# Attention bias added in place in the PSUM score bank, with no SBUF buffers for the biased scores

**Profiler page.** The page is one execution under the profiler, slowest core; times in us unless marked ns, Lnnn a source line. Parts: engine busy times, 40 slices in busy tenths (PEclk is TensorE's granted clock), DMA queues, the critical chain, the costliest instruction groups (busy, mean ns, idle before and its releaser), DMA issues.

```text
span 2970.8 us, 52961 instructions; the slowest of 8 cores (2956.7 to 2970.8 us)
## 1 busy us (share of the span) xinstructions
PE 2514.7 (85%) x16804; PEld 1481.4 (50%) x16804; DVE 1452.2 (49%) x2974; ACT 1147.7 (39%) x1846; POOL 966.7 (33%) x1510
## 2 busy tenths in 40 slices
PE   6869999999932466765988888987999999999998
PEld 6745555555510244444766666763444444444443
DVE  0014666666643455553233333335787755555552
ACT  0015777777632222222222222224556543333331
POOL 0002111111122456563333333234444444333333
PEclk9769999999955678877999999998999999999999
DMA  9653333332179655544255533326944522222222
GB/s 218 181 194 113 97 94 94 94 94 79 48 147 227 180 125 130 135 119 114 65 135 132 132 94 86 96 83 130 169 71 68 102 70 85 84 90 91 91 75 80
DMA packets 391474, 335.00 MB, mean 113 GB/s; under 512 B 193698, under 2 KB 336290, under 8 KB 390692
## 3 DMA queue, kind: packets, MB, share of 16 engines
q1 hardware_dynamic: 354324, 295.44, 35.9%
q0 software_dynamic: 36880, 36.18, 8.9%
HBM read 261.57 MB, written 106.18 MB: 124 GB/s over the span
## 4 chain that ended last, share of the span: by engine, by line
PE 72%; DMA 9%; DVE 8%; issue 4%; POOL 4%; ACT 2%; SPq 0%; DVEq 0%; POOLq 0%; ACTq 0%
PE psum_all L1529 19%; PE psum_all L1545 11%; PE psum_all L710 9%; PE psum_all L1285 4%; PE psum_all L1289 4%; PE psum_all L1307 4%; PE psum_all L705 4%; PE psum_all L1298 3%; DMA t_V<-vr 3%; PE psum_all L418 3%; PE psum_all L754 3%; DMA t_wa<-w_ada 2%; PE psum_all L1294 2%; DVE t_S L1138 2%; PE psum_all L771 2%
## 5 line engine op out<-in xcount | busy, mean ns | idle before, releaser
L1565 ACT ACTIVATE t_ct<-psum_all,sb_cst 128x512 f32<-128x512 f32 x352 | 272.0, 777 | 241.3 <-PE psum_all L1529 240.4
L1598 DVE SCALAR_TENSOR_TENSOR t_ct<-psum_all,sb_cst,t_ct 128x512 f32<-128x512 f32 x352 | 260.9, 747 | 125.9 <-ACT t_ct L1565 125.8
L710 PE MATMUL psum_all<-t_w,t_hx 128*128 128x512 bf16 x1344 | 318.4, 381 | 0.0
L1529 PE MATMUL psum_all<-t_h2b,t_wu 128*128 128x512 bf16 x1408 | 305.9, 380 | 13.2 <-DMA t_h2b<-hx2T 13.2
L1529 PE MATMUL psum_all<-t_h2b,t4n_wu 128*128 128x512 bf16 x1408 | 305.0, 379 | 0.0
L1669 POOL TENSOR_TENSOR t_hT<-t_ct 128x512 bf16<-128x512 f32 (+1 forms) x176 | 192.1, 1091 | 296.6 <-ACT t_ct L1571 295.7
L1605 DVE SCALAR_TENSOR_TENSOR t_ct<-psum_all,sb_cst,t_ct 128x512 f32<-128x512 f32 x352 | 246.6, 743 | 0.0
L626 ACT ACTIVATE t_PT<-t_T 128x512 bf16<-128x512 f32 x312 | 187.7, 628 | 124.9 <-DVE t_T L850 123.0
L850 DVE TENSOR_TENSOR t_T<-psum_all,t_btab 128x512 f32<-128x512 f32 x308 | 197.7, 683 | 72.9 <-PE psum_all L754 72.2
L1529 PEld LDWEIGHTS psum_all<-t_h2b,t_wu 128*128 128x128 bf16 x1408 | 138.0, 98 | 180.9 <-issue 16.2
L1529 PEld LDWEIGHTS psum_all<-t_h2b,t4n_wu 128*128 128x128 bf16 x1408 | 137.7, 98 | 166.2
(11 more groups left out here) (149 smaller groups left out, 4227.4 us busy)
## 6 DMA issues: line engine op xcount, KB each, us to landing
t_xt<-x SPq DMA_DIRECT2D x64, 512.0 KB, 4.2
t_wa<-w_ada SPq DMA_DIRECT2D x12, 2048.0 KB, 12.1
t_V<-vr SPq DMA_DIRECT2D x67, 256.0 KB, 5.2
x<-t_x SPq DMA_DIRECT2D x32, 512.0 KB, 5.3
t_h2b<-hx2T SPq DMA_DIRECT2D x16, 1024.0 KB, 11.9
t_x1b<-x SPq DMA_DIRECT2D x32, 512.0 KB, 4.4
y<-t_x SPq DMA_DIRECT2D x31, 512.0 KB, 2.9
t_oTb<-oT SPq DMA_DIRECT2D x16, 768.0 KB, 7.0
```

The lines of the kernel that those rows point to most:

```text
L710: i = w.e.matmul(pb[:, :], hx[:, ko, i_ * 128:(i_ + 1) * 128], w1[:, ko, c0:c0 + 512], start=(ko == 0), stop=(ko == 7))
L1529: i = w.e.matmul(banks[UP_BANKS[u % 6]][:, 0:FB], wu[:, k, part * 1408 + fp * 128:part * 1408 + (fp + 1) * 128], h2b_r[q % 2][:, k, :], st ...
L1565: w.e.activation(ct_all[:, F % 3, part, 2:FB + 2], banks[UP_BANKS[u % 6]][:, 0:FB], AF.Identity, scale=cw[:, fch, 0:1], bias=cbias[:, fch: ...
L1598: w.e.scalar_tensor_tensor(ct[:, 1:FB + 1], pu[:, 0:FB], cw[:, fch, 1:2], ct[:, 1:FB + 1], ALU.mult, ALU.add).then_inc(S5["v_c1"].sem, 1)
```

**Timings so far.**

| what | before |
|---|---|
| time, median of 3 runs (lowest to highest) | 2973.89 us (2968.45 to 2974.03) |
| the profiled execution: its time, its span on the slowest core | 2972.56 us, 2970.8 us |
| busy over the whole span: PE, DVE, ACT, POOL | 85%, 49%, 39%, 33% |
| line 850 (bias add), x308 | 197.7 us, mean 683 ns |
| line 626 (exponential) from `t_T`, x312 | 187.7 us, mean 628 ns |

**Reference program.**

```python
def _na_latent(q, k, v, kc, vc, rpb):
    ...
        bias = rpb[:, dr[None, :, None], dc[:, None, :]]
        s_loc = jnp.einsum('bhqd,bhiqjd->bhqij', q_row, k_win) + bias[None]
        s_loc = s_loc.reshape(b, h, w, kh * kw)
        s_ctx = jnp.einsum('bhqd,bhcd->bhqc', q_row, kc)
        p = jax.nn.softmax(jnp.concatenate([s_loc, s_ctx], axis=-1).astype(jnp.float32), axis=-1).astype(v.dtype)
        ...
        return (jnp.einsum('bhqij,bhiqjd->bhqd', p_loc, v_win)
                + jnp.einsum('bhqc,bhcd->bhqd', p_ctx, vc))
```

**Patch.** VectorE writes the biased scores back to the PSUM bank that it reads; ScalarE takes the exponential from that bank for all pairs; the score product waits for the exponential of unit u-3 in all cases; the buffers `t_T` and the waits for them are gone.

```diff
-        T_all = T("t_T", [128, 4, 512], F32)
...
     def act1_P(w, p):
...
             if kt < 32:
                 w.wait_ge(S1["v_T"], loc_nth[u] + 1)
-                src = T_all[:, loc_nth[u] % 4, :]
             else:
                 w.wait_ge(S1["p_S"], u + 1)
-                src = banks[u % 3][:, :]
-            w.e.activation(PT_all[:, u % 4, :], src, AF.Exp).then_inc(S1["a_P"].sem, 1)
+            w.e.activation(PT_all[:, u % 4, :], banks[u % 3][:, :], AF.Exp).then_inc(S1["a_P"].sem, 1)
...
     def pe1_S(w, p):
         qt, kt, first, last = pairs[p]
         for u in (2 * p, 2 * p + 1):
-            if u >= 3:
-                if u - 3 in loc_nth:
-                    w.wait_ge(S1["v_T"], loc_nth[u - 3] + 1)
-                else:
-                    w.wait_ge(S1["a_P"], u - 2)
+            w.wait_ge(S1["a_P"], u - 2)
...
     def dve1_T(w, p):
...
-            il = loc_nth[u]
-            if il >= 4:
-                w.wait_ge(S1["a_P"], loc_unit[il - 4] + 1)
             w.wait_ge(S1["p_S"], u + 1)
             Sv = banks[u % 3][:, :].rearrange("p (h r q) -> p h r q", h=4, r=2)
-            Tv = T_all[:, il % 4, :].rearrange("p (h r q) -> p h r q", h=4, r=2)
             if e1 == e0 + 1:
-                w.e.tensor_tensor(Tv, Sv, btab[:, e0:e0 + 2, g:8:2, :].rearrange("p e h q -> p h e q"), ALU.add
+                w.e.tensor_tensor(Sv, Sv, btab[:, e0:e0 + 2, g:8:2, :].rearrange("p e h q -> p h e q"), ALU.add
                                   ).then_inc(S1["v_T"].sem, 1)
             else:
-                w.e.tensor_tensor(Tv[:, :, 0, :], Sv[:, :, 0, :], btab[:, e0, g:8:2, :], ALU.add)
-                w.e.tensor_tensor(Tv[:, :, 1, :], Sv[:, :, 1, :], btab[:, e1, g:8:2, :], ALU.add
+                w.e.tensor_tensor(Sv[:, :, 0, :], Sv[:, :, 0, :], btab[:, e0, g:8:2, :], ALU.add)
+                w.e.tensor_tensor(Sv[:, :, 1, :], Sv[:, :, 1, :], btab[:, e1, g:8:2, :], ALU.add
                                   ).then_inc(S1["v_T"].sem, 1)
```

More of the change, by code:

```diff
@@ L493, in build @@
                 loc_nth[2 * p + g] = len(loc_nth)
-    loc_unit = {il: u for u, il in loc_nth.items()}
     x_tiles = [32, 33] + list(range(32))
```

**Predicted.** TensorE was taken to bound the first stage, so its waits for a score bank count. Added waits of 16, 4 and 5 us, minus 3 us, made +22 us and a forecast of 2996 us, range 2982 to 3014.

**Effect.** The edit cost 0.87% of the run time.

| what | before | after |
|---|---|---|
| time, median | 2974.03 us (5 runs) | 3000.09 us (2995.58 to 3007.36, 5 runs) |
| ratio after to before, 95% interval | | 1.0087 (1.0060 to 1.0114) |
| last transpose of the first stage starts, core 7 | 836.32 us | 864.96 us |
| from the first score product to that transpose, median of the eight cores (lowest to highest) | 567.1 us (566.7 to 567.4) | 595.4 us (595.1 to 595.8) |
| TensorE's waits ahead of the score products, core 7, 215 us to the end of the stage | 13.5 us in 26 places | 43.9 us in 52 places |

The kernel is slower by 0.87%, some 26 us. In some executions of a program on all eight cores one die runs at a lower clock and takes longer; the ratios here leave those executions out.

A forecast was written before the change was run, and what follows sets the result against it.

The forecast's parts named there:

- the sum of +22 us: First stage: 16 us, 4 us and 5 us more waiting, minus 3 us, giving 22 us more kernel time.
- TensorE bounds the stage and neither of the other engines gains from less work: First stage, to about 835 us: TensorE busy 96.94 of 100 us, so its waits for a score bank count.
- The add costs about the same with its output in PSUM: VectorE's add in the first stage: still one pass of 512 columns, about 683 ns.
- 0.6 us more at each of some 26 places where VectorE is late and TensorE waits already, 16 us: First-stage slots with scalings or rotary products before the add: the later bank release adds 16 us of TensorE waits.
- Another 4 us in slots that had had a little slack, behind the rotary products: Rotary slots of the first stage, with a little slack before: 4 us more in total.
- 5 us in the last three query tiles, where no projection covers the chain: First stage's end: product, add, exponential uncovered, some 13 local pairs at 0.4 us each, 5 us more.
- 3 us taken off for stalls that let VectorE catch up: First stage: TensorE's stalls give VectorE time to catch up, 3 us less.
- Later stages start behind a barrier and keep the delay: After the first stage: later stages begin behind a barrier, so the +22 us stays.
- The strongest way to the other side: First stage: earlier add end and shorter ScalarE reads shrink late slots, about 2966 us; faster by over 0.2%: chance 0.07.

**Why the prediction was right.**

The main cause of the 26 us is the later release of one PSUM bank. With three score banks and two units to a pair, the next pair's score product goes into the bank of the first unit of the pair before. Formerly the add freed that bank by copying the scores out; with the add in place it is free only when the exponential has read it, 0.70 us later in the slot measured. TensorE sets the time in this stage, so what it waits is lost: its waits ahead of the score products rose from 13.5 to 43.9 us on the core looked at, and the stretch from the first score product to the last transpose of the stage grew from 567.1 to 595.4 us, by 28.2 us, with less than 1 us between the eight cores. Shown on the chip: with the later wait alone, and add and exponential still through SBUF, the kernel took 1.0099 times as long (1.0076 to 1.0122), the waits were 45.5 us and the stretch 599.3 us; with the in-place add on each pair's first unit alone, 1.0080 times, and the stretch was 595.9 us; on its second unit alone, 2978.09 and 2980.36 us against 2979.22, with the waits unchanged at 13.5 us and the stretch at 567.0 us.

The forecast was 2996 us and the measured median 3000.09. The mechanism was the one forecast, but the sum of +22 us came near partly by luck: one of its terms had the right size for another reason, and one failed.

Point by point, with the prediction's terms:

- TensorE bounds the stage and neither of the other engines gains from less work: right. The exponential became 29 ns shorter (628 to 599 ns) on ScalarE, and nothing came of it.
- The add costs about the same with its output in PSUM: right, 693 ns against 683.
- 0.6 us more at each of some 26 places where VectorE is late and TensorE waits already, 16 us: right. There are 23 such places in each of the two kernels, all before a score product with context keys, where VectorE's scaling of new tokens stands ahead of the add (the rotary products, named beside it, had cost no wait before). Their waits went from 12.0 us to 27.8 us (17 of 1.01 or 1.02 us, 6 of 1.76), 15.8 us more, which is 0.69 us each.
- Another 4 us in slots that had had a little slack, behind the rotary products: the size was right by luck, 15 new waits of 0.15 to 0.36 us, 4.0 us together. Only three of them, 0.5 us, are behind the rotary products alone. In the other 12, 3.5 us, the exponential was held up on ScalarE by the normalisation of new tokens, the squares in six and the scaling in six, each over 1 us; the rows below show one (start, duration, engine, line, operation, wait before it): the scaling, the exponentials behind it, and the score product that waits for the first of them. An exponential of a local pair that is late on ScalarE had cost TensorE nothing at the score bank while the add freed it; the change ties the score product to ScalarE's other work too.

```profile
334.60 1.17 ACT L611 ACTIVATE t_xn<-t_xt,sb_smalls 128x1024 bf16<-128x1024 f32 x1
...
335.65 1.10 ACT L622 ACTIVATE t_PT<-psum_all 128x512 bf16<-128x512 f32 x2
...
336.41 0.40 PE L746 MATMUL psum_all<-t_qring,t_kring 64*128 64x128 bf16 x8 [0.34 <-ACT t_PT L622]
```

- 5 us in the last three query tiles, where no projection covers the chain: a little low. From the last projection group to the end of the stage it took 36.1 us before (800.83 to 836.90) and 42.2 us after (823.34 to 865.54), 6.1 us more. In a row of local pairs there, one pair follows the other after 2.22 us instead of 1.67, as the two pairs of rows behind this list show, of the kernel before and then of the kernel after. The waits there rose by more than that, 10.6 us ahead of the score products, since those ahead of the product with V fell from 5.2 to 2.6 us: part of the new wait took the place of an old one.
- 3 us taken off for stalls that let VectorE catch up: this term failed, and is the largest part of what the sum lacked. The late places repeat in every block at the same points, and between them VectorE had already been on time; a block of 512 tokens grew by 77.95 - 74.17 = 3.78 us, its waits by 5.46 - 2.00 = 3.46 us, with nothing given back. The other 0.32 us a block is in TensorE's busy time (72.17 to 72.49 us), which the forecast did not have; why it grew was not looked into. The three grown terms make 15.8 + 4.0 + 6.1 = 25.9 of the stretch's 28.2 us, and this about makes up the rest.
- Later stages start behind a barrier and keep the delay: right as far as the times show, 28.2 us in the stretch and some 26 us in the kernel's time, whose interval is 18 to 34 us. Whether the later stages gave back a little is not settled: from the last transpose to the end of the core it is 2132.2 us before and 2126.9 us after (medians of the eight cores of one execution each), with over 10 us between the cores of either.

```profile
830.25 0.61 PE L754 MATMUL psum_all<-t_qring,t_kring 64*128 64x128 bf16 x8
...
831.92 0.61 PE L754 MATMUL psum_all<-t_qring,t_kring 64*128 64x128 bf16 x8
```

```profile
858.38 0.61 PE L746 MATMUL psum_all<-t_qring,t_kring 64*128 64x128 bf16 x8 [1.12 <-ACT t_PT L622]
...
860.60 0.61 PE L746 MATMUL psum_all<-t_qring,t_kring 64*128 64x128 bf16 x8 [1.05 <-ACT t_PT L622]
```

In the first of these pairs of rows no wait stands before the score products; in the second each waits over 1 us for the exponential of the pair before.

The strongest way to the other side was that a shorter exponential and a faster add would shrink the late slots. The exponential did become shorter, but 29 ns gained are little against 0.70 us of longer hold, and the add became 10 ns longer.

The Trainium skill, Perfetto Trace Analysis, section on optimizing Tensor performance, under Matmuls, says that independent matmul groups should rotate through different PSUM banks, so that the evacuation of one group overlaps the matmuls of the next. This case's trace agrees: three banks were nearly enough for that while evacuating a local unit meant one add of 0.68 us (13.5 us of waits), and are too few, by up to 1.76 us a time and 43.9 us in all, once it means an add and an exponential.

**What to carry to other kernels.**

A copy out of PSUM that looks redundant may be what frees the bank. Before taking it out, count the banks and ask which operation of which unit the next matmul into that bank waits for, then put the added hold (here one exponential) against the slack in the slots where the evacuating engines are late, not in the mean slot. Count whatever else the engine of the added operation does there: 12 of the 15 small new waits came from ScalarE's other work. Where the slack is short, only some units have to keep the early release: here the second unit of each pair could go in place without a measured loss, the first could not.

**What the runs showed of the hardware that had not been expected.**

VectorE adding a PSUM operand and an SBUF table back into the same PSUM bank took 693 ns for 128x512 fp32, only 10 ns more than with the output in SBUF (683 ns). In the two kernels that mix both forms it was 689 against 686 ns (second unit of each pair in place) and 694 against 679 ns (first unit).

ScalarE's exponential of 128x512 fp32 took 599 ns from PSUM and 628 ns from SBUF, 29 ns less. The Trainium skill, Perfetto Trace Analysis, section on optimizing Scalar/DVE operations, gives ScalarE about 93 ns of access overhead per instruction on SBUF and 51 ns on PSUM, as engine-busy times, which would be 42 ns less, an estimate; the trace agrees in direction, with a smaller difference.
